# A hybrid attention and expert layer on 8 cores: weight blocks split one block further ahead, own forget sums transposed later

**Profile.** One profiled execution on the slowest core, in us unless ns is written; L12 is line 12 of the kernel. 1 busy time (PEld: TensorE's weight loads), 2 busy tenths in 40 slices (PEclk: granted clock), 3 DMA queues, 4 the chain that ended last, 5 costly groups with the idle time before them and its releaser, 6 DMA issues.

```text
span 414.8 us, 5021 instructions; the slowest of 8 cores (398.4 to 414.8 us)
## 1 busy us (share of the span) xinstructions
PE 285.5 (69%) x1892; PEld 159.9 (39%) x1892; DVE 215.7 (52%) x548; ACT 104.0 (25%) x234; POOL 128.0 (31%) x102
## 2 busy tenths in 40 slices
PE   5899969499999999998984718541534343333565
PEld 2687447376667788754532101100001000000222
DVE  1872584156554444012738997449844544544542
ACT  4740304213545641012114221121102300000023
POOL 3020331846335500000450725451542432421000
PEclk9999988678877888888875555555555555555779
DMA  6969879921231237969799999999999999999960
GB/s 195 249 179 308 269 158 239 400 84 52 77 125 52 47 156 277 283 256 307 239 290 328 342 344 338 347 338 344 336 316 339 342 347 340 344 330 341 339 203 27
DMA packets 21161, 106.06 MB, mean 256 GB/s; under 512 B 3409, under 2 KB 4177, under 8 KB 12434
## 3 DMA queue, kind: packets, MB, share of 16 engines
q0 software_dynamic: 9360, 67.11, 47.9%
q1 hardware_dynamic: 11778, 38.64, 29.8%
HBM read 105.46 MB, written 1.46 MB: 258 GB/s over the span
## 4 chain that ended last, share of the span: by engine, by line
DMA 39%; PE 38%; issue 11%; DVE 7%; POOL 4%; ACT 1%; SPq 0%; POOLq 0%; DVEq 0%; ACTq 0%
DMA turned_ring<-in_experts,idx 21%; DMA query_ring<-in_experts,idx 17%; PE banks L746 7%; PE banks L585 4%; PE banks L589 4%; PE banks L586 4%; PE banks L579 3%; PE banks L581 2%; PE banks L580 2%; PE banks L649 2%; PE banks L902 2%; POOL w_lo L479 2%; DMA w_raw<-in_w_blocks 2%; PE banks L659 1%; POOL turned_ring L520 1%
## 5 line engine op out<-in xcount | busy, mean ns | idle before, releaser
L520 POOL DMA_INDIRECT first_ring<-in_experts,idx x30 | 33.9, 1130 | 104.1 <-DVE idx L1489 52.8
L902 PE MATMUL banks<-first_ring,spread 128*32 128x256 f32 x240 | 31.1, 610 | 45.1 <-DVE spread L1551 45.0
L1541 DVE CUSTOM_DVE_ANT_0 first_ring<-x_dup,first_ring 128x1024 f32<-128x1024 f32 x30 | 36.6, 1223 | 27.6 <-DMA first_ring<-in_experts,idx 27.6
L479 POOL TENSOR_TENSOR w_lo<-w_raw,w_hi 128x1024 fp32r<-128x1024 f32 x12 | 28.8, 2407 | 62.4 <-ACT w_hi L921 62.4
L902 PE MATMUL banks<-turned_ring,spread 128*32 128x256 f32 x192 | 24.9, 616 | 31.6 <-DVE spread L1551 31.6
L1074 ACT ACTIVATE act_z<-z 128x1 f32<-128x1 f32 x64 | 12.8, 202 | 131.4 <-DVE z L1541 131.3
L1541 DVE CUSTOM_DVE_ANT_0 turned_ring<-x_dup,turned_ring 128x1024 f32<-128x1024 f32 x24 | 29.3, 1222 | 26.6 <-DMA turned_ring<-in_experts,idx 26.6
L520 POOL DMA_INDIRECT turned_ring<-in_experts,idx x23 | 27.1, 1180 | 30.7 <-PE banks L902 21.7
L902 PEld LDWEIGHTS banks<-first_ring,spread 128*32 128x32 f32 x240 | 5.9, 137 | 68.8 <-DVE spread L1551 68.1
L579 PE MATMUL banks<-nT_hi,w_hi 128*128 128x512 f32 x64 | 30.7, 479 | 0.0
L585 PE MATMUL banks<-w_hi,nT_hi 128*128 128x512 f32 x64 | 28.5, 445 | 2.3 <-POOLq L487 2.3
(11 more groups left out here) (219 smaller groups left out, 512.0 us busy)
## 6 DMA issues: line engine op xcount, KB each, us to landing
w_raw<-in_w_blocks SPq DMA_DIRECT2D x16, 512.0 KB, 7.2
wq_sb<-in_w_q SPq DMA_DIRECT2D x4, 1024.0 KB, 9.3
w_o<-in_w_out SPq DMA_DIRECT2D x2, 2048.0 KB, 22.7
w_query<-in_w_query SPq DMA_DIRECT2D x2, 2048.0 KB, 7.7
w_query_late<-in_w_query SPq DMA_DIRECT2D x2, 2048.0 KB, 10.5
w_g_early<-in_w_gate SPq DMA_DIRECT2D x1, 2560.0 KB, 18.9
rel_bias<-rel_skew SPq DMA_DIRECT2D x2, 1024.0 KB
x_sb<-in_x SPq DMA_DIRECT2D x3, 512.0 KB, 8.1
```

Of the source, the lines that this page charges most:

```text
L479: nc.gpsimd.tensor_tensor(w_lo[:, s, :], w_raw[:, b % RAW_RING, :], w_hi[:, s, :].bitcast(F32), ALU.subtract).then_inc(lo_made, 1)
L520: nc.gpsimd.indirect_dma_start(out=gathered_rows(j, 0, 2 * D), out_offset=None, in_=experts, in_offset=bass.IndirectOffsetOnAxis(ap=idx[:, ...
L902: t = nc.tensor.matmul(banks[quarter(r), Y_BANKS[j // GROUP_PICKS], 0:QUARTER_D], spread[:, j % 2, :], gathered_rows(j, D + r * QUARTER_D, ...
L1541: nc.vector.tensor_tensor_reduce(out=rows_in, in0=x_dup[j // GROUP_PICKS][:], in1=rows_in, scale=1.0, scalar=0.0, op0=ALU.mult, op1=ALU.ad ...
```

**Old kernel.**

| what | value |
|---|---|
| device time, median of 3 (lowest to highest) | 410.39 us (409.16 to 419.16) |
| span of the profiled execution, slowest core (core 2) | 414.8 us |
| spans of the eight cores in it | 398.4 to 414.8 us |
| busy: TensorE, VectorE, GpSimd, ScalarE | 69%, 52%, 31%, 25% of the span |
| TensorE busy, 50 to 57 us / 74 to 80 us | 3.27 us / 0.24 us |
| TensorE's granted clock, 62 to 74 us / 78 to 84 us / 85 to 120 us | 0.89 / 0.50 / 0.81 |
| DMA, 74 to 80 us / 85 to 120 us | 410 GB/s / 92 GB/s |
| output weights w_o (2 x 2048 KB), issued 57.89 us, from issue to landing | 22.7 us, median of two |
| chain that ended last | DMA 39%, TensorE 38%, issue 11%, VectorE 7%, GpSimd 4% |

**Computes.**

```python
def reference(x, p, mix_norm, w_in, ...):
    n = rms_norm(h, mix_norm)
    h = h + hybrid_mixer(n, w_in, ...) # below
    h = h + peer(rms_norm(h, peer_norm), ...) # 8 heads, top 16 experts a token, gathered rows
    h = h + sigmoid(rms_norm(h, ple_norm) @ ple_w_gate) * (p @ ple_w_proj)

def hybrid_mixer(n, w_in, ...):
    q_f, k_f, v_f, f_logit, q_d, k_d, v_d = split(n @ w_in)
    q_f, k_f = rms_norm per head of 64
    q_d, k_d = rms_norm per half head of 32
    cf = cumsum(log_sigmoid(f_logit + b_f))
    group A: softmax(q_f k_f^T * scale + cf[t] - cf[s] + mask) v_f
    group B: (softmax(q_d1 k_d1^T + bias) - lam * softmax(q_d2 k_d2^T + bias)) v_d
    return concat(A, rms_norm(B)) @ w_out
```

**Modification.** High parts of the blocks 5, 6 and 7, not only 5 and 6, are made ahead of the loop over the pairs, on ScalarE and on GpSimd, so each later block is made one turn of the loop earlier (blocks 8, 9, 10, 11, 12, then 13 and 14, then 15). On GpSimd the low part of a block now stands ahead of the bias sum of the same turn. The step `own_forget`, a matmul that turns the core's own forget sums into columns, comes after chunk 7 of the first key unit, not after chunk 2. The number and sizes of all operations are the same.

```diff
+        AHEAD = 4
-        BLOCKS_BESIDE = {0: (7,), 1: (8,), 2: (9,), 3: (10,), 4: (11,), 5: (12, 13), 6: (14, 15)}
+        BLOCKS_BESIDE = {0: (8,), 1: (9,), 2: (10,), 3: (11,), 4: (12,), 5: (13, 14), 6: (15,)}
...
-                for b in range(K_BLOCK + 3):
+                for b in range(K_BLOCK + AHEAD):
                     if b in DVE_BLOCKS:
...
                     nc.gpsimd.tensor_tensor(k_lo[:], k_sq[:], k_hi[:].bitcast(F32), ALU.subtract).then_inc(k_low, 1)
+                    for b in BLOCKS_BESIDE.get(n, ()):
+                        low_part(b)
                     if n < PAIRS:
 
                         if n == 0:
...
                         nc.gpsimd.tensor_tensor(heads, heads, d_mask[:].unsqueeze(1).to_broadcast([P, 2, SEQ]),
                                                 ALU.add).then_inc(bias_ready, 1)
-                    for b in BLOCKS_BESIDE.get(n, ()):
-                        low_part(b)
...
-                after(K_UNIT, 2, own_forget)
+                after(K_UNIT, 7, own_forget)
                 after(K_UNIT + 1, 1, turn_queries)
...
-                for b in range(K_BLOCK + 1, K_BLOCK + 3):
+                for b in range(K_BLOCK + 1, K_BLOCK + AHEAD):
                     high_part(b)
```

**After the run.** The edit cost 1.2% of the run time.

| | kernel before | changed kernel |
|---|---|---|
| device time, median (lowest to highest) | 412.0 us (409.16 to 419.16), four executions | 417.23 us (414.11 to 418.97), four executions |
| ratio, with its 95% interval | | 1.0117 (1.0062 to 1.0173) |
| span of the profiled execution's slowest core | 414.8 us (core 2) | 412.3 us (core 0) |

The changed kernel is slower by 1.2%; the medians differ by 5.2 us.

A forecast was written before the change was run, and what follows sets the result against it. TensorE's key units, with two waits, set the change: 1.5 us gained then lost, key means 2.3 us earlier, but block 9's load delays kT. Sum plus 1.6 us or somewhat more, giving 412.0 us, range 407.5 to 415.5.

The forecast's parts named there:

- slower, through that load: ScalarE at 73.15 us must make block 9's high part, whose load lands late; TensorE's unit needing kT starts 1.6 us later.
- the term for the load of block 9: Load from 61.45 us, behind the output weights, put to land at 84.5 us, giving kT at 87.5 us.
- the row that was read: Profile rows for block 9's load: issued at 61.45 us, with up to 24.5 us to landing.
- 0 to 3 us more: Estimate on top of 1.6 us, if the granted clock, 0.50 from 78 to 84 us before, falls again.
- the new wait: TensorE's wait before the unit that needs the second pair's kT, made late by block 9's load.
- the first wait of 3.73 us: TensorE's wait for the own forget sums in the key units; moving their transposition was to remove it.
- 3.5 us come back at the queries: TensorE waits about 3.5 us at the queries' transposition instead; about 1.5 us gained, all lost in the second wait.
- the key means come 2.3 us sooner: With block 7's low part no longer behind GpSimd's bias sum, key means start near 77.5 us instead of 79.76.
- later units are fed in time: TensorE's units after the one delayed by block 9 get their inputs in time either way.
- the gathers only move along: The gathers shift with the earlier delay; no further loss or gain claimed there.

**Why the prediction was right in direction and wrong in size.**

**The main cause.** The change makes ScalarE create block 9's high part one turn of its loop sooner, ahead of the second pair's inverse roots, but the load of block 9 is issued where it was, behind 4 MB of output weights. The load landed 1.3 to 1.5 us after the second half of these weights on every core. ScalarE stood 16.07 us for it on the slowest core, TensorE then 7.54 us for the second pair's keys, and all eight cores began that pair's scores 6.75 us later than before. With block 9's load alone moved ahead of the output weights, the rest of the change kept, those scores began at 88.53 us, where the kernel before had them (88.54), and the cores ended 2.7 us sooner than in the kernel before, at like clock. With the blocks split at their old distance, the rest of the change kept, the cores ended 2.8 us sooner. The loss is thus the extra block ahead meeting a load that is not there. Beside the kernel before on one chip, the changed kernel's cores ended 5.4 us later at like clock (407.5 against 402.1 us).

**Said: slower, through that load.** Right: this is the mechanism that the traces show step by step.

**Said: 412.0 us, range 407.5 to 415.5. Measured: a median of 417.23 us, 1.0117 times the kernel before.** The step that failed is the term for the load of block 9: it was put to land at 84.5 us, so that the TensorE unit that needs the second pair's keys would start 1.6 us later. Over the eight cores that unit started 5.6 us later (92.66 against 87.05 us). The 4.0 us that are missing are, but for 0.1, three parts. First, 1.5 us: the row that was read gives more than 84.5: an issue at 61.45 us and 24.5 us to landing are 85.95, and the load did land at 85.98 us in the kernel before. With that, the same sum gives 3.1 us, and on that core the unit was 3.0 us late in the changed kernel (88.85 against 85.88). Second, 1.1 us: the row is of one core, and one of the earliest. In the kernel before, the load was issued at 61.45 to 67.75 us and landed at 84.89 to 92.03 us, in the mean at 88.29, which is 1.2 us after the mean start of that unit, and 0.1 us after it on the core that was read. These two parts stood in the trace before. Third, 1.3 us: in the changed kernel the load landed at 89.56 us in the mean, later again; 0.8 of it is a later issue (65.56 against 64.72 us), and why is not shown.

The forecast's level would have been met by luck elsewhere: on another chip the changed kernel took 413.85 us, but the kernel before took 406.5 beside it, not the 410.39 from which the forecast started.

The Trainium skill, DMA: Bandwidth & Descriptors, section Queues, rings and completion order, states that each DMA engine takes descriptors in ring order, though a later one may finish its write before an earlier one. By the first half a block's load queued behind two of 2048 KB is taken up after them. The trace agrees: on each of the eight cores the load landed 1.3 to 1.5 us after the second of them. On core 0 it took 24.93 us from its issue, and 13.04 us where it was issued ahead of them.

**Said: 0 to 3 us more, if the granted clock falls again in the new wait.** Right. On the core that the sum was made for, the unit began 3.0 us later than before, and the scores behind its first chunk 4.0 us later (91.48 against 87.46). The 1 us between them is matmuls of 0.63 instead of 0.43 us, at a granted clock of 0.50 from 89 to 92 us, where the kernel before had 0.81 from 85 to 88. Over eight cores it is 1.1 us: 6.75 at the scores, 5.6 at the unit.

**Said: the first wait of 3.73 us goes, 3.5 us come back at the queries, 1.5 us are gained and then lost again.** Half right. With the forget sums turned later and nothing else changed, 0.36 and 3.42 us were left of the two waits, and the cores ended as before (401.7 against 401.6 us). In the full change the first wait was 2.43 us, and the queries were turned no sooner (64.69 against 64.22 us, means of eight). Missed was that GpSimd's third low part runs beside VectorE's step c_rows, which stands ahead of the own forget sums and took 2.4 us with it and 0.65 in each kernel without it. This costs the end little: it comes before the wait for the bias rows, and with block 9 loaded early it was still in the kernel (2.42 us there too), which was not slower than the kernel before.

The Trainium skill, SBUF — State Buffer, section Terms, states that VectorE and GpSimd arbitrate for one shared port pair, held for a full instruction, while the loser blocks. The trace agrees: c_rows, started at 56.10 us on core 0, ended at 58.52, just after the low parts at 58.24.

**Said: without the low part between bias sum and k_lo, the key means come 2.3 us sooner.** Right in kind. With that order and the blocks split at their old distance, the second pair's k_lo started 2.0 us sooner (78.02 against 80.00). In the full change it was 1.1 us (78.89), as the bias rows came later in that execution (76.56 against 75.41 us).

**Said: later units are fed in time, and the gathers only move along.** Right: 6.75 us at the second pair are 5.8 at the third (104.90 against 99.08) and 5.3 at the first gather. From there to the end the first profiled execution took 2.3 us longer than the kernel before (216.3 against 214.0 us), but a second one of the same kernel did not (214.2); what made the difference is open.

**What to carry to other kernels.**

Before moving a consumer forward, look up where its load is issued, what is queued in front of it, and when it landed, on all cores and not on one: a step further ahead that meets its load too early costs time. Moving the load along takes the cost away, but doesn't by itself make the step worth anything: here the cores ended at 398.9 us with the extra block ahead and its load moved, and at 398.8 without it. An engine that works in order passes such a wait on to work that has nothing to do with it; with the inverse roots put ahead of the high part on ScalarE, the wait only moved to GpSimd, which also works in order, and the cores ended 6.8 us later than those of before. And where several parts of a change are mixed, the parts can have opposite signs: here the low part ahead of the bias sum was worth 2.8 us together with the later forget sums, which alone were worth nothing.

**What the runs showed of the hardware.**

Whether a core had the lower or the higher mean granted clock moved its end more than any edit here: for the kernel before, 413.1 against 401.6 us on one chip. The clock went by neighbours. In each of the 39 executions of all these kernels on the two chips, the cores 0 and 1 were both above 0.74 or both below 0.72, and so were 2 and 3, 4 and 5, and 6 and 7, in many combinations. In an execution of the kernel with the blocks split at the old distance, cores 0 to 5 had 0.75 to 0.77 and cores 6 and 7 had 0.71, and these two ended at 407.2 and 409.6 us, the other six at 394.2 to 403.0. With the forget sums turned later and nothing else changed, the ratio came out as 0.9687 from this alone, while cores of like clock ended where they did (401.7 against 401.6 us). What sets the clock of a pair was not tried.
